# Second layer's conditioning: from one-row matmuls in the second block to multiply-and-sum on VectorE in the first, folded by one-column matmuls

## Chip, cores and metric

The kernel runs on one core of a Trainium2 chip. The metric is the device time of one execution in microseconds (us), the median of several runs. A difference under 0.2% (4.7 us here) can't be told from no change.

## What is computed

Three stacked blocks of a transformer-like model on one sequence of 256 tokens with 1024 features, all in f32. The second block has two layers, and each of them is steered by a conditioning vector:

```python
def ada_mod(cvec, w, b):
    m = jax.nn.silu(cvec) @ w + b
    return m.reshape(cvec.shape[:-1] + (N_MOD, cvec.shape[-1]))
# second_block, layer i
m = ada_mod(c, ada_w[i], ada_b[i])[:, None]
hn = modulate(rms_norm_2(h, norm1_g[i]), m[:, :, 0], m[:, :, 1])
if is_even or ctx_later:
    mc = ada_mod(c_ctx, ada_w[i], ada_b[i])
```

`ada_w[i]` is 1024x6144, 25 MB per layer; it meets one vector (layer 1) or two (layer 0, `c` and `c_ctx`). Layer 1 needs no `c_ctx`, because the context is not used after layer 0. After the attention or convolution part of each layer comes a mixture of 16 experts.

## The kernel before

All weights pass through `ring`, six slots of 2 MB in SBUF. `weight_chunks` fixes the order of the chunks once; SyncE (SP) issues the loads in that order, and the load of chunk n waits until chunk n-6 has been used. An engine waits for its chunk with `await_chunk`. The order of the work on each engine is written out by hand: `block1_pe`, `block1_dve` and so on for the first block, `even_pe`, `even_dve` for layer 0 of the second, then `moe_pe` and the rest. Engines wait for each other by named steps (`signals`, `after`). PSUM has eight banks; `claim` waits until the last reader of a bank is done, `lend` names that reader.

**Block 1.** Eight projections `in5, in0, in1, in4, in6, in2, in3, in7` (`dense_pe`, L647): 16 matmuls each, 128x512 outputs in two banks, tile 0 evacuated by ScalarE (ACT), tile 1 by VectorE (DVE) in `copy_acc` (L678). In between DVE runs `head_norm_dve` (L488 to L501) for queries and keys, which waits for GpSimd (POOL) once per norm. Then 64 attention units with the projections `gm` beside them, then the two branch products (`branch_a0, a1, b0, b1`), whose results DVE gates and adds (L1194 to L1198) after it has normalised the context (`norm_in_place_dve`, L466 to L471); then `out1_0, out1_1` with the residual on DVE (L860).

**Conditioning.** Each layer's `ada_w` is 12 chunks (pieces). `ada_rows_pe` (L950) uses the two columns of `spad`, padded with zeros to 32 columns, as the stationary operand, the weights as the moving one: 8 matmuls of 32x512 per piece, four column groups side by side. All 12 pieces of a layer add into one bank; `ada_rows_act` copies it, `ada_columns_pe` turns the rows into columns, `ada_columns_dve` adds the bias into `mod`, and `scales_dve` makes the scales. Layer 0's pieces run in block 1, layer 1's in the second block: two after `ev_glu0`, two after `ev_glu1`, two after `ev_q`, six in the first five steps of the attention `b2` (two in the first), and the columns in its step 8.

**Even layer.** `even_pe`: `ev_ctx`, the turn of `hx`, `gates_pe(0)`, `ev_own`, `ev_glu0`, `ev_glu1` (`dense_T_pe`, L662), `ev_q`, the turns of `hm0`, `kx`, `qx` (L561), then `attention_pe("b2")`. DVE runs the 31-tap convolution (`conv31`, L1485) on one channel tile between `ev_glu0` and `ev_glu1`, on two others in pieces up to and inside the attention, and the rotary steps (L1527 to L1543); POOL runs it on the fourth tile. Step 9 of the attention (`LN_AT`) sums the convolution's output on PE (L1408), once all tiles are done.

Of the kernel before, what the change touches and what calls it, by code (L numbers as in the profile page):

```python
# [210 lines left out]
def weight_chunks(A):  # L211
# [11 lines left out]
    ada = iter([(f"ada{l}_{i}", l, i) for l in range(2) for i in range(12)])  # L223

    def conditioning(n=1):
        for _ in range(n):
            name, l, i = next(ada)
            whole(name, A["ada_w_2"][l], 0, 8, 512 * i, 512 * i + 512)

    for i in IN_ORDER:  # L230
        whole(f"in{i}", w_in, 0, 8, 512 * i, min(512 * i + 512, 3864))
        conditioning(ADA_AFTER_IN.get(i, 0))
        if i == 1:
            whole("cmp_k", A["cmp_w1_k"][0], 0, 16, 0, 256)
            whole("cmp_v", A["cmp_w1_v"][0], 0, 16, 0, 256)
    for i in range(4):
        whole(f"gm{i}", w_in, 0, 8, 3864 + 512 * i, 3864 + 512 * i + 512)
        conditioning(4 if i < 2 else 0)
    whole("branch_a", A["w_branch_a"][0], 0, 4, 0, 1024)
# [48 lines left out]
def program(nc, A, out, planned):  # L288
# [12 lines left out]
    with ctx:  # L301
# [632 lines left out]
        spad_of = spad, view(2048, 8, C_WIDTH)  # L934
        ada_row = p1[:, :, KC:KC + 256], view(1280, 2, 256)
        ADA_BANK, GM_BANK = (5, 5), 3

        def ada_rows_pe(c):

            t_ = nc.tensor  # L940
            l, i = c // 12, c % 12
            name = f"ada{l}_{i}"
            await_chunk(t_, name)
            waits(t_, (act_s, f"spad{l}"))
            if i == 0:
# [8 lines left out]
        def ada_rows_act(l):
            nc.scalar.wait_ge(*pe_s.after(f"ada.r{l}"))
            nc.scalar.activation(ada_row[l], bank[ADA_BANK[l]][:, :].rearrange("p (t n) -> p t n", t=2), ACT.Copy).then_inc(*act_s.signals(f"ada.c{l}"))

        def ada_columns_pe(l):
            t_ = nc.tensor
            t_.wait_ge(*act_s.after(f"ada.c{l}"))  # L960
# [2106 lines left out]
```

## Time and profile before

| what | value |
|---|---|
| runs, us | 2337.26, 2338.75, 2340.25 (median 2338.75) |
| profiled execution, span of core 0 | 2336.8 us |
| PE busy | 1970.9 us, 84% |
| DVE busy | 595.7 us, 25% |
| mean granted PE clock | 0.930 |
| chain that ended last | PE 64%, DMA 32%, DVE 2% |

The profiler gives the span from the first to the last instruction; no time of that execution beyond it is shown, and it lies 2.0 us under the median of the three runs. In the trace every f32 matmul of the program is counted twice (16 matmuls in the code are "x32"). "Granted clock" 1.00 is 2.4 GHz, 0.50 is 1.2 GHz.

### The profile page before, as it was taken

Reading aid. Unit: us, or ns where it says so; the run is one execution under the profiler, and the core shown is the slowest. Engines: PE = TensorE matmul, PEld = TensorE weight load, DVE = VectorE, ACT = ScalarE, POOL = GpSimd, SP = SyncE. Lnnn points to the kernel's source line nnn. Section 1 sums busy time; section 2 is a strip of 40 time slices with the busy share of each in tenths; the row PEclk is TensorE's granted clock in tenths of the full one; section 3 lists DMA queues with packets and bytes.
Section 4 is the critical chain, followed back from the end, with each engine's and each line's share of the span. In section 5 each row is a group of like instructions: output and inputs, shape, how many; then the busy total and the mean of one; then the engine's idle time right before and its main releaser. Section 6 shows DMA issues by size and latency. Waiting matters only on the chain.

```text
span 2336.8 us, 30368 instructions
## 1 busy us (share of the span) xinstructions
PE 1970.9 (84%) x12645; PEld 1158.8 (50%) x12645; DVE 595.7 (25%) x1686; ACT 291.0 (12%) x750; POOL 131.9 (6%) x177
## 2 busy tenths in 40 slices
PE   8999999899666655699966556659999999999999
PEld 4444547465322222387532222224568854548874
DVE  1323336822000000022210000003634421334530
ACT  1023411331000000010200000001510001300000
POOL 0100004600000000000000000001200000010000
PEclk9999999999888788799997888889999999999999
DMA  9566446928999999996799999999234444324420
GB/s 358 203 236 244 164 162 226 385 74 350 425 426 426 426 426 426 405 257 226 293 424 426 427 426 426 426 424 346 79 110 144 144 137 169 108 72 144 160 111 18
DMA packets 191439, 634.48 MB, mean 272 GB/s; under 512 B 6529, under 2 KB 90641, under 8 KB 158840
## 3 DMA queue, kind: packets, MB, share of 16 engines
q1 hardware_dynamic: 186912, 623.78, 68.9%
q0 software_dynamic: 1504, 5.83, 0.7%
q10 hardware_dynamic: 2936, 3.66, 0.5%
q8 instruction: 61, 1.00, 0.2%
q14 instruction: 26, 0.21, 0.0%
HBM read 632.15 MB, written 1.09 MB: 271 GB/s over the span
## 4 chain that ended last, share of the span: by engine, by line
PE 64%; DMA 32%; DVE 2%; ACT 1%; issue 1%; POOL 0%; SPq 0%; ACTq 0%; DVEq 0%
DMA ring<-in_moe_w_down 32%; PE bank L662 17%; PE bank L647 17%; PE bank L2571 6%; PE bank L2048 4%; PE bank L999 3%; PE bank L747 2%; PE bank L713 1%; PE bank L950 1%; PE bank L738 1%; PE bank L2223 1%; PE bank L2032 1%; PE bank L1950 1%; PE bank L2527 1%; DVE arena L1485 1%; PE bank L561 1%
## 5 line engine op out<-in xcount | busy, mean ns | idle before, releaser
L2032 PE MATMUL bank<-ring,arena 128*32 128x256 f32 x3968 | 304.2, 462 | 183.7 <-DMA ring<-in_moe_w_up 111.2
L2032 PEld LDWEIGHTS bank<-ring,arena 128*32 128x32 f32 x3968 | 139.1, 128 | 335.8 <-DMA ring<-in_moe_w_up 146.0
L647 PE MATMUL bank<-ring,hT 128*128 128x512 f32 (+2 forms) x704 | 297.0, 579 | 5.0 <-DVE hT L2211 2.9
L662 PE MATMUL bank<-xn,ring 128*128 128x256 f32 x1280 | 276.6, 379 | 0.0
L662 PEld LDWEIGHTS bank<-xn,ring 128*128 128x128 f32 x1280 | 243.2, 190 | 33.1
L2048 PE MATMUL bank<-ring,arena 128*32 128x256 f32 x1984 | 162.1, 484 | 82.4 <-DMA ring<-in_moe_w_down 72.3
L647 PEld LDWEIGHTS bank<-ring,hT 128*128 128x128 f32 x704 | 132.8, 191 | 156.2 <-issue 153.8
L2048 PEld LDWEIGHTS bank<-ring,arena 128*32 128x32 f32 x1984 | 72.7, 133 | 159.4 <-DMA ring<-in_moe_w_down 88.4
L2571 PE MATMUL bank<-ring,arena 128*128 128x512 f32 x352 | 151.6, 592 | 0.0
L1841 DVE TENSOR_TENSOR arena<-arena,bank 128x256 f32<-128x256 f32 x32 | 13.5, 422 | 494.1 <-ACT arena L1902 494.1
L662 PE MATMUL bank<-hT,ring 128*128 128x256 f32 x512 | 111.3, 379 | 1.3 <-ACT arena L1353 1.3
L1902 ACT ACTIVATE arena<-bank 128x256 f32<-128x256 f32 x32 | 12.3, 384 | 772.6 <-PE bank L2032 772.6
L2571 PEld LDWEIGHTS bank<-ring,arena 128*128 128x128 f32 x352 | 66.8, 190 | 82.9 <-issue 82.3
L662 PEld LDWEIGHTS bank<-hT,ring 128*128 128x128 f32 x512 | 97.0, 190 | 15.4 <-issue 2.3
L1844 DVE TENSOR_TENSOR arena<-bank,arena 128x256 f32<-128x256 f32 x32 | 13.6, 425 | 253.9 <-PE bank L2048 253.9
L2621 DVE SCALAR_TENSOR_TENSOR arena<-arena,cols 128x256 f32<-128x256 f32 x176 | 71.5, 480 | 0.0
L999 PE MATMUL bank<-ring,hT 128*128 128x512 f32 x128 | 69.4, 635 | 0.4 <-ACT arena L1009 0.4
L510 POOL TENSOR_SCALAR stats<-stats 128x1 f32<-128x1 f32 (+7 forms) x34 | 7.7, 225 | 1093.5 <-DVE stats L410 451.4
L2609 DVE TENSOR_TENSOR arena<-bank,arena 128x512 f32<-128x512 f32 x44 | 30.4, 692 | 152.5 <-PE bank L662 140.8
L647 PE MATMUL bank<-ring,arena 128*128 128x512 f32 (+1 forms) x160 | 64.8, 562 | 2.9 <-ACT arena L579 2.9
L747 PE MATMUL bank<-arena,pT_buf 128*128 128x64 f32 (+1 forms) x408 | 63.4, 280 | 0.5 <-ACT pT_buf L770 0.3
L747 PEld LDWEIGHTS bank<-arena,pT_buf 128*128 128x128 f32 x408 | 57.7, 203 | 6.6 <-ACT p_buf L779 2.0
(409 smaller groups left out, 1857.3 us busy)
## 6 DMA issues: line engine op xcount, KB each, us to landing
ring<-in_moe_w_gate SPq DMA_DIRECT2D x62, 2048.0 KB, 26.4
ring<-in_moe_w_up SPq DMA_DIRECT2D x62, 2048.0 KB, 26.1
ring<-in_moe_w_down SPq DMA_DIRECT2D x62, 2048.0 KB, 26.2
ring<-in_ada_w SPq DMA_DIRECT2D x24, 2048.0 KB, 10.7
ring<-in_w_up SPq DMA_DIRECT2D x44, 1024.0 KB, 7.6
ring<-in_w_in SPq DMA_DIRECT2D x11, 2048.0 KB, 17.0
ring<-in_w_down SPq DMA_DIRECT2D x10, 2048.0 KB, 7.8
ring<-in_w_out SPq DMA_DIRECT2D x6, 2048.0 KB, 21.5
```

The lines of the kernel that those rows point to most:

```text
L561: ins = nc.tensor.transpose(bank[b][0:n, at:at + tokens], src(t), constant("ident", tokens)[:, 0:tokens])
L647: ins = t_.matmul(bank[b][:, 0:n], lhsT(k)[:, P * t:P * t + P], w[:, k, c0:c0 + n], start=(k == 0), stop=(k == kt - 1))
L662: ins = t_.matmul(bank[b][:, 256 * (j % 2):256 * (j % 2) + 256], w[:, k, P * j:P * j + P], rhs[:, k, :], start=(k == 0), stop=(k == 7), sk ...
L713: t_.matmul(score_bank(i, scores)[:, 0:u["keys"]], u["q"], u["k"], start=True, stop=True)\
L738: ins = t_.transpose(bank[6 + j % 2][0:n, P * k:P * k + P], p[:, P * k:P * k + n], ident)
L747: ins = t_.matmul(bank[j % 2][:, 0:v.shape[-1]], pT_buf[0:n, j % 2, P * k:P * k + P], v, start=(k == 0), stop=(k == len(u["v"]) - 1))
L999: ins = t_.matmul(bank[GM_BANK][:, :], hT[:, k, P * t:P * t + P], slot(name)[:, k, :], start=(k == 0), stop=(k == 7))
L2032: ins = t_.matmul(bank[4][32 * j:32 * j + 32, at:at + 256], xs_now[b][:, 4 * (c % 2) + k, :], w(k)[:, 256 * j:256 * j + 256], start=(c % 2 ...
L2048: ins = t_.matmul(bank[6][32 * j:32 * j + 32, 0:256], hidT[b][:, f % 2, 32 * (f // 2):32 * (f // 2) + 32], w(k)[:, 256 * j:256 * j + 256], ...
L2571: ins = t_.matmul(bank[b][:, :], actT[:, f, P * t:P * t + P], w[:, k, 512 * half:512 * half + 512], start=(f == 0), stop=(f == FF_TILES - 1))
L2609: v.tensor_tensor(up_buf[i % 2][:, 2 * t:2 * t + 2, 2:2 + S], bank[acc_banks(name) + t][:, :].rearrange("p (k s) -> p k s", s=S), by_token ...
L2621: ins = v.scalar_tensor_tensor(out=dst, in0=src, scalar=w, in1=dst, op0=ALU.mult, op1=ALU.add)
```

## The change

The 12 pieces of layer 1 are loaded during block 1 and leave PE. DVE multiplies the 8 rows of weights that a partition holds by the matching values of `c_silu` and adds them into one of six buffers of 512 columns in `ada_sum` (the tile `spare`): per piece one TENSOR_SCALAR (L997 of the changed kernel) and seven SCALAR_TENSOR_TENSOR (L1000), each of which waits for the one before. What remains is the sum over 128 partitions. `ada_fold_pe` does it for four pieces at a time: 16 matmuls with 128 columns of the sum as the stationary operand and a column of ones as the moving one (L1012), each giving 128x1. `ada_fold_dve` adds the bias. Fold 0 stands before projection `in6`, fold 1 before `branch_b0`, fold 2 after `gates_pe(0)`. The matmuls, the copy, the turn into columns and the `c_ctx` scale of layer 1 are gone, and the copy of `spad` with them.

```diff
+ADA_BY_DVE = {"in0": 1, "in1": 1, "cmp_v": 1, "in4": 1, "in6": 1, "in2": 1, "in3": 1, "branch_a": 1, "branch_b": 2, "out1_0": 2}
+ADA_BATCH = 4
...
+    def by_dve(name):
+        conditioning(1, ADA_BY_DVE[name])
...
-        conditioning(ADA_EVEN[i])
     whole("ev_q", ev, 0, 8, 0, 512)
-    conditioning(12 - sum(ADA_EVEN[:2]))
...
+        def ada_sums_dve(*pieces):
+            v = nc.vector
+            v.wait_ge(*act_s.after("c silu"))
+            for i in pieces:
+                name = f"ada1_{i}"
+                await_chunk(v, name)
+                if i >= 6:
+                    v.wait_ge(*pe_s.after(f"ada1.fold{(i - 6) // ADA_BATCH}"))
+                w, acc = slot(name), ada_sum[:, i % 6, :]
+                for k in range(8):
+                    if k == 0:
+                        ins = v.tensor_scalar(acc, w[:, k, :], c_silu[:, k:k + 1], None, ALU.mult)
+                    else:
+                        v.wait_ge(*dve_s.latest())
+                        ins = v.scalar_tensor_tensor(out=acc, in0=w[:, k, :], scalar=c_silu[:, k:k + 1], in1=acc, op0=ALU.mult, op1=ALU.add)
+                    ins.then_inc(*dve_s.signals(*([f"used {name}"] if k == 7 else [])))
+
+        def ada_fold_pe(m):
+            t_ = nc.tensor
+            claim(FOLD_BANK)
+            t_.wait_ge(*dve_s.after(f"used ada1_{ADA_BATCH * m + ADA_BATCH - 1}"))
+            for n in range(ADA_BATCH):
+                i = ADA_BATCH * m + n
+                for b in range(4):
+                    features = slice(b, 512, 4) if i // 2 in (3, 4) else slice(P * b, P * b + P)
+                    ins = t_.matmul(bank[FOLD_BANK][:, 4 * n + b:4 * n + b + 1], ada_sum[:, i % 6, features], constant("one"),
+                                    start=True, stop=True, skip_group_check=True)
+            ins.then_inc(*pe_s.signals(f"ada1.fold{m}"))
+            lend(FOLD_BANK, (dve_s, f"ada1.m{m}"))
...
+            ada_sums_dve(1)
             loaded(v, "rows")
...
             head_norm("k_norm_a", KA, 8, 1)
+            ada_sums_dve(2, 3)
             copy_acc("in4", in_dst[4], [1])
             head_norm("q_norm_b", QB, 8, 4)
+            ada_fold_dve(0)
+            ada_sums_dve(4)
             copy_acc("in6", in_dst[6], [1])
...
             scales_dve(0)
+            ada_sums_dve(7)
             for w in range(2):
                 if w == 1:
+                    ada_fold_dve(1)
+                    ada_sums_dve(8)
                     v.wait_ge(s_side2["ctx"], 16)
                     norm_in_place_dve("nctx", ctx_raw)
...
+            ada_sums_dve(9)
-            residual_dve("out1_0", 0)
+            residual_dve("out1_0", 0, after=lambda t: ada_sums_dve(10 + t))
             residual_dve("out1_1", 1)
...
             ins.then_inc(*pe_s.signals("cmp.gT"))
             lend(6, (act_s, "cmp.gTc"))
+            ada_fold_pe(0)
             project_and_condition(6)
...
             gates_pe(0)
+            ada_fold_pe(2)
...
-                if step < 12 - ADA_FIRST:
-                    ada_rows_pe(12 + ADA_FIRST + step)
-                elif step == ADA_COLUMNS:
-                    ada_columns_pe(1)
...
-                        sp.wait_ge(*pe_s.after(f"used {before}"))
+                        sp.wait_ge(*(dve_s if before.startswith("ada1") else pe_s).after(f"used {before}"))
```

Where it moves instructions (a row "x7" is seven of the kind; line numbers past 220 are higher in the changed kernel). **DVE between the key norm and `in6`**, before:

```order
L501 TENSOR_TENSOR arena<-arena,rows 128x512 [waits dve_steps] x2
L678 COPY arena<-bank 128x512 [waits pe_steps]
L488 TENSOR_TENSOR s_buf<-arena 128x1024 [waits act_steps,dve_steps]
L491 TENSOR_REDUCE stats<-s_buf 128x16 [waits dve_steps]
L494 TENSOR_TENSOR arena<-arena,stats 128x2x512 [waits pool_steps]
L501 TENSOR_TENSOR arena<-arena,rows 128x512 [waits dve_steps] x2
L678 COPY arena<-bank 128x512 [waits pe_steps]
```

and in the changed kernel:

```order
L507 TENSOR_TENSOR arena<-arena,rows 128x512 [waits dve_steps] x2
L997 TENSOR_SCALAR spare<-ring,stats 128x512 [waits landed1,act_steps]
L1000 SCALAR_TENSOR_TENSOR spare<-ring,stats,spare 128x512 [waits dve_steps] x7
L997 TENSOR_SCALAR spare<-ring,stats 128x512 [waits landed3]
L1000 SCALAR_TENSOR_TENSOR spare<-ring,stats,spare 128x512 [waits dve_steps] x7
L684 COPY arena<-bank 128x512 [waits pe_steps]
```

Pieces 2 and 3 stand between the key norm and the copy of `in4`. On **PE, ahead of `in6`**, the changed kernel has fold 0 behind the second turn of the compressed keys, and it waits for DVE:

```order
L1314 MATMUL bank<-const,p_buf 128x64 [waits act_steps]
L1314 MATMUL bank<-const,p_buf 128x64
L1012 MATMUL bank<-const,spare 128x1 [waits dve_steps,act_steps]
L1012 MATMUL bank<-const,spare 128x1 x15
L653 MATMUL bank<-ring,hT 128x512 [waits act_steps,landed4]
```

**DVE between `branch_a1` and `branch_b0`**, changed kernel; before, L1194 was followed at once by the context norm (the rows from L472 on):

```order
L1247 TENSOR_TENSOR arena<-bank,arena 128x512 [waits pe_steps]
L1020 TENSOR_TENSOR mods<-bank,cols 128x16 [waits pe_steps]
L997 TENSOR_SCALAR spare<-ring,stats 128x512 [waits pe_steps,landed0,act_steps]
L1000 SCALAR_TENSOR_TENSOR spare<-ring,stats,spare 128x512 [waits dve_steps] x7
L472 ISA s_buf,stats<-arena 128x1024 [waits dve_steps,loaded_ctx]
L472 ISA stats 128x1
L472 ISA s_buf,stats<-arena 128x1024 [waits dve_steps]
L472 ISA stats 128x1
L477 TENSOR_SCALAR arena<-arena,stats 128x1024 [waits pool_steps]
```

The bias of fold 1 (L1020, which waits for PE) and piece 8 now stand ahead of the context norm. **PE from the gates to `ev_glu1`**, before:

```order
L1343 MATMUL bank<-const,mods 32x128 x7
L647 MATMUL bank<-ring,hT 128x256 [waits dve_steps,act_steps,landed0]
...
L662 MATMUL bank<-hT,ring 128x256 x15
L950 MATMUL bank<-ring,arena 32x512 [waits act_steps,landed2]
L950 MATMUL bank<-ring,arena 32x512 x7
L950 MATMUL bank<-ring,arena 32x512 [waits act_steps,landed3]
L950 MATMUL bank<-ring,arena 32x512 x7
L662 MATMUL bank<-hT,ring 128x256 [waits act_steps,landed4]
```

and in the changed kernel:

```order
L1400 MATMUL bank<-const,mods 32x128 x7
L1012 MATMUL bank<-const,spare 128x1 [waits dve_steps,act_steps]
L1012 MATMUL bank<-const,spare 128x1 x15
L653 MATMUL bank<-ring,hT 128x256 [waits dve_steps,act_steps,landed0]
...
L668 MATMUL bank<-hT,ring 128x256 x15
L668 MATMUL bank<-hT,ring 128x256 [waits act_steps,landed2]
```

Fold 2 stands ahead of `ev_own`, and nothing stands between the two halves of `ev_glu`.

## Rows read from the trace of the kernel before

**Rows 1.** The page, part 1: busy us of each engine, share of the span.
```profile
PE 1970.9 (84%) x12645; PEld 1158.8 (50%) x12645; DVE 595.7 (25%) x1686; ACT 291.0 (12%) x750; POOL 131.9 (6%) x177
```

**Rows 2.** Timeline, PE, block 1: start us, us, engine, line, what [idle before].
```profile
89.52 0.46 PE L1260 MATMUL bank<-const,p_buf 64*128 64x64 f32 x4
...
288.54 27.71 PE L647 MATMUL bank<-ring,xn 128*128 128x512 f32 x64 [1.05 <-DVE scales L982]
```

**Rows 3.** Timeline, DVE, block 1 up to the end of the branches.
```profile
78.13 1.42 DVE L501 TENSOR_TENSOR arena<-arena,rows 128x512 f32<-128x512 f32 x2
...
303.38 1.22 DVE L466 CUSTOM_DVE_ANT_0 s_buf<-arena 128x1024 f32<-128x1024 f32 x1
...
312.92 0.69 DVE L1196 TENSOR_TENSOR s_buf<-bank,arena 128x512 f32<-128x512 f32 x1 [1.72 <-PE bank L647]
...
316.28 0.69 DVE L1196 TENSOR_TENSOR s_buf<-bank,arena 128x512 f32<-128x512 f32 x1 [1.94 <-PE bank L647]
317.01 0.69 DVE L1198 TENSOR_TENSOR arena<-arena,s_buf 128x512 f32<-128x512 f32 x1
```

**Rows 4.** Timeline, DVE, layer 1's short convolution: operations that wait for each other.
```profile
1067.23 0.35 DVE L2128 TENSOR_SCALAR arena<-arena,cols 128x256 f32<-128x256 f32 x1
1067.62 1.00 DVE L2130 SCALAR_TENSOR_TENSOR arena<-arena,cols 128x256 f32<-128x256 f32 x2
```

**Rows 5.** Groups by line, whole trace: x count | busy us, mean ns | idle before.
```profile
L2154 DVE SCALAR_TENSOR_TENSOR x_sb<-x_sb,stats,rows 128x1024 f32<-128x1024 f32 x2 | 2.5, 1278 | 0.0
L1414 PE MATMUL bank<-const,xn 128*128 128x1 f32 x16 | 1.9, 251 | 0.0
L1343 PE MATMUL bank<-const,mods 128*32 128x128 f32 x32 | 1.3, 278 | 0.0
L962 PE MATMUL bank<-const,arena 128*128 128x24 f32 x16 | 3.9, 329 | 0.0
L965 PE MATMUL bank<-const,arena 128*64 128x8 f32 x32 | 3.3, 274 | 0.0
```

**Rows 6.** Chain of waits, second block: start us, us on the chain, what.
```profile
382.75 3.57 PE bank L950 x32
...
417.83 3.57 PE bank L950 x32
...
467.55 2.84 PE bank L1408 x8
...
476.65 1.81 PE bank L1414 x16
```

**Rows 7.** Timeline, DVE, even layer up to the end of the convolution.
```profile
384.67 19.79 DVE L1485 SCALAR_TENSOR_TENSOR arena<-arena,cols 128x256 f32<-128x256 f32 x30
...
424.01 0.69 DVE L1543 TENSOR_TENSOR arena<-arena,stats 128x512 f32<-128x512 f32 x1 [0.43 <-POOL stats L513]
426.01 0.81 DVE L585 COPY arena<-bank 128x256 f32<-128x256 f32 x2 [1.30 <-PE bank L561]
...
430.70 0.69 DVE L810 TENSOR_REDUCE row_min<-bank 128x1 f32<-128x512 f32 x1 [1.44 <-PE bank L713]
431.43 3.95 DVE L1485 SCALAR_TENSOR_TENSOR arena<-arena,cols 128x256 f32<-128x256 f32 x6
...
452.66 2.59 DVE L1485 SCALAR_TENSOR_TENSOR arena<-arena,cols 128x256 f32<-128x256 f32 x6
```

**Rows 8.** Timeline, PE, attention b2, steps 8 and 9.
```profile
456.81 2.08 PE L713 MATMUL bank<-arena 64*128 64x512 f32 x4 [1.59 <-ACT p_buf L779]
```

**Rows 9.** Stretches: busy us and count per engine, granted PE clock, DMA share, GB/s.
```profile
430.00:448.00 18.00, 17.62 (x140) 7.64 (x140) 17.02 (x30) 4.78 (x12) 17.17 (x20) 1.00 1.05 386
448.00:456.00 8.00, 5.48 (x40) 3.21 (x32) 7.82 (x20) 3.06 (x9) 0.38 (x1) 1.00 1.07 423
456.00:468.00 12.00, 11.20 (x54) 9.34 (x55) 6.91 (x20) 6.05 (x16) 0.00 (x0) 0.50 0.90 375
600.00:650.00 50.00, 30.95 (x382) 14.86 (x378) 2.59 (x8) 0.77 (x2) 0.00 (x0) 0.83 1.01 426
```

More of the change, by code:

```diff
@@ L222, in weight_chunks, with conditioning @@
     w_in = A["w_in"][0]
[L223 to L227, printed above, removed]
+    ada = [iter([(f"ada{l}_{i}", l, i) for i in range(12)]) for l in range(2)]
+    def conditioning(layer, n):
+        for name, l, i in itertools.islice(ada[layer], n):
             whole(name, A["ada_w_2"][l], 0, 8, 512 * i, 512 * i + 512)
+    def by_dve(name):
+        conditioning(1, ADA_BY_DVE[name])
     for i in IN_ORDER:
         whole(f"in{i}", w_in, 0, 8, 512 * i, min(512 * i + 512, 3864))
-        conditioning(ADA_AFTER_IN.get(i, 0))
+        conditioning(0, ADA_AFTER_IN.get(i, 0))
+        if f"in{i}" in ADA_BY_DVE:
+            by_dve(f"in{i}")
         if i == 1:
@@ L235, in weight_chunks @@
             whole("cmp_v", A["cmp_w1_v"][0], 0, 16, 0, 256)
+            by_dve("cmp_v")
     for i in range(4):
         whole(f"gm{i}", w_in, 0, 8, 3864 + 512 * i, 3864 + 512 * i + 512)
-        conditioning(4 if i < 2 else 0)
-    whole("branch_a", A["w_branch_a"][0], 0, 4, 0, 1024)
-    whole("branch_b", A["w_branch_b"][0], 0, 4, 0, 1024)
+        conditioning(0, 4 if i < 2 else 0)
+    for w in "ab":
+        whole(f"branch_{w}", A[f"w_branch_{w}"][0], 0, 4, 0, 1024)
+        by_dve(f"branch_{w}")
     for i in range(2):
         whole(f"out1_{i}", A["w_out"][0], 0, 8, 512 * i, 512 * i + 512)
+        if i == 0:
+            by_dve("out1_0")
     def moe(l):
@@ L954, in ada_rows_act @@
[L954 to L958, printed above, removed]
+            ins.then_inc(*pe_s.signals(f"used {name}", *(["ada.r0"] if i == 11 else [])))
+        def ada_rows_act():
+            nc.scalar.wait_ge(*pe_s.after("ada.r0"))
+            nc.scalar.activation(ada_row, bank[ADA_BANK][:, :].rearrange("p (t n) -> p t n", t=2), ACT.Copy).then_inc(*act_s.signals("ada.c0"))
@@ L978, in scales_dve, with ada_fold_dve @@
+        def ada_fold_dve(m):
+            n = 4 * ADA_BATCH
+            nc.vector.wait_ge(*pe_s.after(f"ada1.fold{m}"))
+            nc.vector.tensor_tensor(mod[:, 1].rearrange("p v k c -> p (v k) c")[:, n * m:n * m + n, 0], bank[FOLD_BANK][:, 0:n],
+                                    col("ada_b_2", 48 + n * m, n), ALU.add).then_inc(*dve_s.signals(f"ada1.m{m}"))
         def scales_dve(l):
@@ L1015, in beside_pe @@
                 ada_rows_pe(ADA_STEPS[step])
-            for l, at in ADA_LAST.items():
-                if step == at + 2:
-                    ada_columns_pe(l)
+            if step == ADA_LAST + 2:
+                ada_columns_pe()
         def beside_act(step):
@@ L1100, in block1_act @@
                 a.activation(g, g, ACT.Sigmoid).then_inc(*act_s.signals(f"gm{i}.sigmoid"))
-            waits(a, (pe_s, "y.T3"))
-            a.activation(spad_of[1], spad, ACT.Copy).then_inc(*act_s.signals("spad1"))
             turn_evac("hctx", hctx_items, 0)
@@ L1422, in layer_norm_sums @@
                     ins.then_inc(*pe_s.signals("ln2"))
-            attention_pe("b2", units2, before=turned("kx", kx_items) + turned("qx", qx_items), also=beside_b2)
+            attention_pe("b2", units2, before=turned("kx", kx_items) + turned("qx", qx_items), also=layer_norm_sums)
             lend(LN_BANK, (dve_s, "ln y"))
```

81 lines of the change are left out of this document (37 added, 44 removed).

## The prediction

> **What bounds the kernel now.** I read the page first [rows 1], then the chain of waits for the stretches that the change touches, then the timelines of PE and DVE there. The page gives PE 84% and DVE 25% of the span: as a mean, the change moves work from the full engine to the idle one. The stages say more. Block 1 (0 to 352 us) is PE's: its projections follow each other without a gap. The stage from `ev_glu0` to the end of the convolution (383 to 462 us) is not: the chain of waits still names PE up to 421 us, with three pairs of conditioning pieces of 3.57 us on it [rows 6], but DVE works there almost without a gap too, from 384.67 on, and waits 0.43 and then 1.30 us only at 424 to 426 us [rows 7]. From 430.7 to 462 us DVE is the bound. The expert stages are bound by DMA (share 1.01 at 426 GB/s with PE 62% busy [rows 9]), but their stream restarts when PE frees the first slots, so a shift ahead of them moves the end by as much. The question is what PE gains in a stage that DVE bounds, and what the new work costs in a stage that PE bounds.
>
> **Price of a piece on DVE.** With operands in SBUF and each operation waiting for the last, the 256-wide TENSOR_SCALAR starts 0.39 us before the next one, and two SCALAR_TENSOR_TENSOR take 1.00 us, so one is 0.48 and the next starts 0.04 later [rows 4]. At 1024 columns one is 1.28 us [rows 5]; between the two, 512 columns take 0.75 us, 0.79 with the gap. The TENSOR_SCALAR at 512 I put at 0.52. A piece is 0.52 + 7 x 0.79 = 6.0 us, twelve are 72 us. Bounds: 5.5 us (0.69 us per operation, the time of the 512-wide L1198 in [rows 3], with the gap) to 6.5 us.
>
> A rule of the Trainium skill speaks against this part. The Vector Engine (DVE) Microarchitecture Reference, section "Points that are easy to get wrong", says that the scalar-tensor-tensor shape runs at half throughput with two SBUF sources that aren't bf16. The rows differ: 1024 columns in 1.28 us is near one column per ns [rows 5]. By the rows a piece is 6.0 us; by the rule it would be about 9.8, which is a rival below.
>
> **Price of a fold.** It is 16 matmuls with a fresh stationary operand of 128 columns, 32 in the trace's count. The nearest row is L1414, also one column against the ones: 16 in the trace's count take 1.81 us on the chain [rows 6], 0.113 each, because loading the stationary operand, not the one column, sets the pace. So a fold is 32 x 0.113 = 3.6 us of PE. The low bound is L1343 with 32 stationary columns, 1.3/32 = 0.04 each [rows 5], 1.4 us a fold; a strided fold could cost a little more than 3.6.
>
> **Block 1, what is added** (times on the clock of before).
> - Fold 0. DVE ends the key norm at 78.13 + 1.42 = 79.55 [rows 3], then pieces 2 and 3 to 91.6. PE is at the fold at 89.98 [rows 2]: 1.7 us of waiting and 3.6 of work, **+5.3**. Behind the waiting PE stand `in6` and all else. If DVE were fast enough, 3.6 would be left. The copies of `in4` and `in6` come late by 2 us at most; the other pair of banks is in use meanwhile, so this costs nothing.
> - Pieces 0, 1, 4, 5, 6, 7 lie in gaps of DVE that are longer than 5.5 us, or end within 0.6 us of the tile they delay: nothing, and 1 us each if the price were 7 us.
> - Fold 1. PE does it at 302.4, the end of `branch_a1` (288.54 + 27.71/2 [rows 2]), to 306.0. DVE waits for it, then sums piece 8 to 312.2, and only then normalises the context. From 303.38 to 317.70 DVE took 14.3 us for that norm and the four merges, of which 1.72 + 1.94 were waits for PE [rows 3], so its own chain is 10.7 us. It ends at 322.9 instead of 317.70, and `m` and `out1_0` wait for it: **+5.2**, 3.6 of them also PE's own. Here a wait is turned round: DVE is late now.
> - Pieces 9 to 11 have 6.9 us each beside the tiles of `out1` (27.7/4), 0.7 of it for the residual: just hidden.
> - Fold 2 stands on PE with nothing late: **+3.6**.
> - Loads: 25 MB more before 350 us. The chunks' places keep each weight some 5 us or more ahead of its use by my count of slots, but four loads in the first 100 us now wait for DVE: nothing, at most +3.
>
> Sum +14.1, between +6 (cheap folds) and +18.
>
> **Second block, what is removed.**
> - The three pairs on PE, 10.7 us. `ev_glu1` ends 3.6 us sooner, but DVE takes it only after its own 19.8 us of convolution [rows 7]. What is late next is DVE's rotary chain, which ends at 424.7 and gains only 0.2 us from an earlier `ev_q`; the waits behind it (1.30 us and the 1.44 us at 430.70 [rows 7]) shrink. `b2` could start 2.5 us sooner at full clock. But PE is then nearly idle from 410 to 424 us, so it will be at 1.2 GHz and do the last turns and the first scores at half speed, which takes some 1.5 us back: 1 to 2.5 us gained.
> - Six pieces inside `b2`, 10.7 us on PE at 3.57 a pair: hidden, since DVE's row minima and six convolution operations per step (3.95 us while POOL runs, 2.59 once it is done [rows 7]) set the step. What DVE gains at the start it keeps only in part, as more of its work falls under POOL's.
> - The turn into columns in step 8, about 3.5 us (half of 3.9 + 3.3 for both layers [rows 5]), stood on the chain between the scores at 456.81 [rows 8] and L1408 at 467.55 [rows 6]: gained in full.
> - What it costs. The granted clock was 1.00 while PE was 98% busy with the pieces (430 to 448), and 0.50 from 456 on, after 8 us with PE 69% busy [rows 9]. Without their 10.7 us the 17.62 busy us of 430 to 448 are 6.9, some 2 us in a full step of 4.5 us, so I take the clock as 0.50 through the steps up to 8. That hardly costs there, until the steps shorten to 3.3 us (3.8 us of PE work at half clock), and PE reaches the scores of step 8 at about 456.6 instead of 456.81. So L1408 ends 3.7 us sooner. If the clock were full, PE would wait only for the convolution at about 460 us, and the gain would be 8.8 us. PE at half clock is itself nearly always busy, and may get the full clock back a little sooner, so I take 4.5, between 3 and 8.8. The Trainium skill (TensorE: Matmul & The Clock Gate, Part 1) holds the slow clock for the default and activity for what releases it, which the stretches bear out.
>
> ACT's copies (0.6 us each) and one scale of 8 columns ran beside PE: nothing.
>
> **Sum:** +14.1 - 4.5 = **+9.6 us** on the profiled execution's 2336.8 us. That span lies 2.0 us under the median of the runs; on the median it gives 2348.4.
>
> **Rivals.**
> 1. *The removed work was on the path* (the other side). If PE, not DVE, sets the even stage, all of 10.7 + 10.7 + 3.5 us go, 25 us, against 14.1: 2338.75 - 11 = 2328. For it: the chain of waits names PE to 421 us. Against: DVE's unbroken busy time [rows 7]. It decides once DVE's gaps between 384 and 462 us, 3 to 4 us in sum now, are a third of what is removed. 8%.
> 2. *Folds at 0.04 us a matmul pass, clock kept.* +14.1 - 6.5 - 4.5 to 8.8: 2338 to 2342. For it: only one column streams. Against: L1414. 10%.
> 3. *The ring.* A load held up by DVE reaches PE late, or a late DVE tile stalls a bank: +4 more, 2353. 12%.
> 4. *Halved SCALAR_TENSOR_TENSOR.* 3.8 us more per piece: +7.6 at fold 0, +3.8 at fold 1, about +4 at `out1`: 2364. 3%.
>
> **Numbers.** The forecast has 67%, and its own range is 2343 to 2353. The range for 8 in 10 takes in most of rival 3 and the dearer half of 2: 2341 to 2355. Faster by over 0.2%: rival 1 and a little, 0.09. Within 0.2% (2334.1 to 2343.4): rival 2 and the low edge of the forecast, 0.13. Slower: 0.78.
>
> **What would show it.** PE waits for DVE ahead of fold 0, about 1.7 us; L1012 takes 3.6 us for 32 in the trace's count; SCALAR_TENSOR_TENSOR at 512 columns has a mean near 0.75 us; `out1_0` starts about 10.6 us later than before and `ev_own` 14; the granted clock is 0.50 between 430 and 455 us (on the old clock), with DVE still busy; the expert stages are unchanged in length. I am wrong if `ev_own` comes under 8 us later, or if L1408 comes over 9 us closer to it.

## The result, and the profile after

The changed kernel takes 2355.3 us, the median of 4 runs (2354.7 to 2356.1), against 2338.75 for the kernel before: ratio 1.0079, 95% interval [1.0067, 1.0091]. A fourth run of the kernel before took 6684.3 us and is left out of the median and of the ratio; with it the median is 2339.5. The change is slower by some 18 us by the ratio, by 16.6 by the medians and by 15.6 us by the profiled executions (spans of 2352.4 and 2336.8). The forecast was 2348.4: the sign was right, the size too small, and the result lies just above the range. The page of the changed kernel, part 1, to be read beside [rows 1]:

```profile
PE 1976.9 (84%) x12525; PEld 1176.7 (50%) x12525; DVE 663.1 (28%) x1780; ACT 289.8 (12%) x749; POOL 131.8 (6%) x177
```

PE has 120 matmul passes fewer (a pass is one matmul in the trace's count), and yet it is busy for 6 us more. That is the first sign that something runs slower, not only later. The timeline of PE in the changed kernel, around the three folds (start us, us, engine, line, what, idle before):

```profile
91.00 4.96 PE L1012 MATMUL bank<-const,spare 128*128 128x1 f32 x32 [1.53 <-DVE spare L1000]
95.83 16.05 PE L653 MATMUL bank<-ring,hT 128*128 128x512 f32 x32
...
308.80 5.57 PE L1012 MATMUL bank<-const,spare 128*128 128x1 f32 x32
314.24 16.08 PE L653 MATMUL bank<-ring,xn 128*128 128x512 f32 x32
...
375.83 7.03 PE L1012 MATMUL bank<-const,spare 128*128 128x1 f32 x32
382.72 9.13 PE L653 MATMUL bank<-ring,hT 128*128 128x256 f32 x32
391.69 27.79 PE L668 MATMUL bank<-hT,ring 128*128 128x256 f32 x128
```

The folds take 4.8, 5.4 and 6.9 us by the starts of what follows, and the products behind them are slow too: `in6` has 16.05 us, where the kernel before has 14.00:

```profile
89.91 14.00 PE L647 MATMUL bank<-ring,hT 128*128 128x512 f32 x32
```

Stretches of the changed kernel (busy us and count of PE, PEld, DVE, ACT, POOL; granted PE clock; DMA share; GB/s) show why:

```profile
91.00:95.80 4.80, 4.80 (x32) 4.80 (x33) 2.90 (x3) 0.00 (x0) 1.66 (x2) 0.73 1.05 387
95.80:98.00 2.20, 2.20 (x4) 1.17 (x5) 0.73 (x1) 0.00 (x0) 1.44 (x1) 0.50 1.05 387
...
314.20:318.20 4.00, 4.00 (x6) 1.86 (x7) 3.61 (x7) 0.00 (x0) 0.00 (x0) 0.50 1.05 393
375.80:382.70 6.90, 6.90 (x36) 6.87 (x33) 0.00 (x0) 0.53 (x2) 0.00 (x0) 0.80 0.01 2
382.70:386.00 3.30, 3.30 (x9) 2.67 (x10) 0.71 (x5) 0.00 (x0) 0.00 (x0) 0.50 0.00 0
```

In and behind every fold the granted clock falls from 1.00 to 0.50 (from 2.4 to 1.2 GHz); the kernel before had 1.00 at those places. DVE's part came out as priced. Its groups by line (x count | busy, mean ns of one | idle before), and its timeline behind fold 1:

```profile
L1000 DVE SCALAR_TENSOR_TENSOR spare<-ring,stats,spare 128x512 f32<-128x512 f32 x84 | 63.2, 752 | 3.0
```
```profile
314.41 0.18 DVE L1020 TENSOR_TENSOR mods<-bank,cols 128x16 f32<-128x16 f32 x1 [4.72 <-PE bank L1012]
314.52 0.48 DVE L997 TENSOR_SCALAR spare<-ring,stats 128x512 f32<-128x512 f32 x1
315.04 5.47 DVE L1000 SCALAR_TENSOR_TENSOR spare<-ring,stats,spare 128x512 f32<-128x512 f32 x7
320.66 1.23 DVE L472 CUSTOM_DVE_ANT_0 s_buf<-arena 128x1024 f32<-128x1024 f32 x1
```

A piece is 6.0 us, and from fold 1 to the last merge, which ends at 331.8, DVE waits 1.12 us for POOL and 0.54 for PE: the stage is DVE's. In the second block PE of the changed kernel idles before the turn of `qx`, then starts `b2` at half clock:

```profile
447.53 1.97 PE L567 MATMUL bank<-const,arena 128*128 128x128 f32 x8 [9.26 <-DVE arena L1586]
450.60 2.08 PE L719 MATMUL bank<-arena 64*128 64x512 f32 x4 [1.10 <-DVE arena L593]
...
484.04 1.96 PE L1453 MATMUL bank<-arena,const 128*128 128x256 f32 x8
485.93 1.13 PE L719 MATMUL bank<-arena 64*128 64x512 f32 x4
...
564.38 1.50 PE L2074 MATMUL bank<-spare,arena 128*32 128x256 f32 x24
```

The ledger, from starts on PE. "Later" is after minus before; both executions differ by -0.5 us already ahead of the first fold.

| stretch of PE | later at its end | of it here | predicted |
|---|---|---|---|
| fold 0: wait 1.5, work 4.8, `in6` slower by 2.1 | +8.0 | +8.4 | +5.3 |
| to the branches (a shorter half-clock spell in `b1`) | +6.5 | -1.5 | 0 |
| branches with fold 1 and piece 8, to `out1_0` | +14.1 | +7.6 | +5.2 |
| `out1` to the gates (pieces 9 to 11) | +14.1 | 0 | 0 |
| fold 2 6.9, `ev_own` slower by 2.0, to `ev_glu0` | +22.9 | +8.9 | +3.6 |
| `ev_glu0` to the first scores of `b2` | +21.0 | -1.9 | -1 to -2.5 |
| `b2` to the end of L1408 (L1453) | +15.6 | -5.4 | with the row above -4.5 |
| to the experts | +15.1 | -0.5 | 0 |
| the rest | +15.6 | +0.5 | 0 |

The second block gave back 7.9 us in all. The three stretches with a fold lost 24.9 where 14.1 were expected. The -1.5 of the second row is no effect of the change: in block 1 PE has a spell at half clock between 225 and 250 us whose place and length differ from execution to execution (before it is 0.56 and 0.75 from 230 to 240 us, in the changed kernel 0.66 from 240 to 245). Two profiled executions of one kernel, `e6_best` and `e11_best_again` below, differ by 3.2 us in that stretch.

### The profile page after: what moved, and what is told of

It reads as the page before. It is cut to its first block, busy times and chain, and to the rows that moved or that the text cites. A ratio compares the mean times of both kernels' runs of the same rounds, so it can differ in the third digit from the quotient of the medians.

```text
span 2352.4 us, 30217 instructions
## 1 busy us (share of the span) xinstructions
PE 1976.9 (84%) x12525; PEld 1176.7 (50%) x12525; DVE 663.1 (28%) x1780; ACT 289.8 (12%) x749; POOL 131.8 (6%) x177
## 4 chain that ended last, share of the span: by engine, by line
PE 61%; DMA 32%; DVE 4%; POOL 1%; issue 1%; ACT 1%; SPq 0%; DVEq 0%; ACTq 0%
DMA ring<-in_moe_w_down 32%; PE bank L668 16%; PE bank L653 16%; PE bank L2613 6%; PE bank L2090 4%; PE bank L1046 3%; PE bank L753 2%; DVE arena L1528 2%; PE bank L719 1%; PE bank L744 1%; PE bank L2265 1%; PE bank L2074 1%; PE bank L1992 1%; PE bank L2569 1%; PE bank L956 1%; PE bank L567 1%
## 5 line engine op out<-in xcount | busy, mean ns | idle before, releaser
L1000 DVE SCALAR_TENSOR_TENSOR spare<-ring,stats,spare 128x512 f32<-128x512 f32 x84 | 63.2, 752 | 3.0
```

The lines of the kernel that those rows point to most:

```text
L1000: ins = v.scalar_tensor_tensor(out=acc, in0=w[:, k, :], scalar=c_silu[:, k:k + 1], in1=acc, op0=ALU.mult, op1=ALU.add)
```

## Experiments

Times are medians, ratios are to the kernel before, measured beside each run. Single executions of one kernel spread over up to 0.5% here, so the stretches in the profiles carry the verdicts: "to the experts" is the time from the start of `ev_glu0` to the first product of the experts, 180.55 us before and 172.69 in the changed kernel.

**The folds with 128 columns.** `e1_wide`:

```diff
-ins = t_.matmul(bank[FOLD_BANK][:, 4 * n + b:4 * n + b + 1], ada_sum[:, i % 6, features], constant("one"),
+ins = t_.matmul(bank[FOLD_BANK][:, 4 * n + b:4 * n + b + 128], ada_sum[:, i % 6, features], constant("one").to_broadcast([P, 128]),
```

> The changed kernel, but the moving operand of every fold matmul has 128 columns of ones instead of one; each of the 16 writes 128 columns of the bank and the next one overwrites all but the first of them, so the values stay the same. Theory A, one-column matmuls let TensorE's granted clock fall: the three folds take 3.8 us each (4.8, 5.4 and 6.9 now), in6, branch_b and ev_own behind them lose their 2 us, the branches keep DVE's share of it, in all -3.1 -2.1 -5.0 = -10.2 us, 2345 us. Theory B, the fold's stationary operands (their loading, the strides) or the wait ahead set its price: nothing changes, 2355 us, granted clock under 1 behind each fold as now.

2350.5 us, ratio 1.0066 [1.0049, 1.0082]. PE's timeline, then the stretches of and behind each fold:

```profile
89.79 3.81 PE L1012 MATMUL bank<-const,spare 128*128 128x128 f32 x32 [1.54 <-DVE spare L1000]
93.44 13.90 PE L653 MATMUL bank<-ring,hT 128*128 128x512 f32 x32
...
305.80 5.68 PE L1012 MATMUL bank<-const,spare 128*128 128x128 f32 x32
311.31 13.90 PE L653 MATMUL bank<-ring,xn 128*128 128x512 f32 x32
...
372.30 5.79 PE L1012 MATMUL bank<-const,spare 128*128 128x128 f32 x32
377.93 7.07 PE L653 MATMUL bank<-ring,hT 128*128 128x256 f32 x32
```
```profile
89.80:93.40 3.60, 3.60 (x32) 3.60 (x33) 2.89 (x3) 0.00 (x0) 0.47 (x2) 1.00 1.06 389
...
311.30:315.00 3.70, 3.70 (x10) 1.73 (x10) 3.35 (x6) 0.00 (x0) 0.00 (x0) 1.00 1.05 391
...
377.90:381.00 3.10, 3.10 (x17) 2.74 (x16) 0.71 (x5) 0.00 (x0) 0.00 (x0) 1.00 0.00 0
```

With 128 times the columns the folds take no more time, and the clock stays at 1.00 at all three places: theory A. From the fold's start to the end of the product behind it, fold 0 gives back 3.3 us and fold 2 as much; in the branches only 0.5, since DVE sets that stage. The 7.1 us gained are less than the 10.2 expected, because folds 1 and 2 still take 5.5 us at full clock. What sets them apart from fold 0 is two pieces each whose stationary operand is read with a stride of four. The whole time shows less of the gain: the ratios of the two kernels (1.0066 and 1.0079) have intervals that overlap, and this profiled execution has a span of 2353.4 us, 1.0 more than the changed kernel's, because everything behind the start of the experts took 7 us longer in it. No run explains these 7 us; the other three executions have spans of 2346.6 to 2348.6.

**No wait ahead of the fold.** `e2_late0` moves `ada_fold_pe(0)` behind `project_and_condition(6)`, and its bias behind piece 5.

> The changed kernel with fold 0 behind in6 instead of ahead of it, so that PE does not wait for DVE there; still one-column matmuls. Theory A (the one-column matmuls lower the clock): only the wait of 1.5 us goes, the fold still takes 4.8 to 5.5 us and 2 us are lost behind it, 2353.8 us. Theory B (the idle wait ahead of fold 0 lowered the clock): the fold takes 3.6 us and nothing behind it is slow, -1.5 -1.2 -2.0, 2350.6 us.

2353.0 us, ratio 1.0086 [1.0066, 1.0107]; between the two forecasts the time alone says nothing. PE's timeline does:

```profile
102.14 4.44 PE L1012 MATMUL bank<-const,spare 128*128 128x1 f32 x32
106.51 1.65 PE L1324 MATMUL bank<-small,pT_buf 128*64 128x64 f32 x12
108.09 15.72 PE L653 MATMUL bank<-ring,hT 128*128 128x512 f32 x32
```

Without a wait ahead the fold is still slow (4.4 us), the short products behind it take 1.65 us (0.99 before) and `in2` 15.7 instead of 14.0. The wait is not what lowers the clock. The profiled execution is 5.4 us shorter than the changed kernel's, but 1.1 of it were there ahead of the fold and 1.7 come from a spell at half clock that it lacks in block 1, so its time decides nothing.

**Fold 2 in PE's idle time.** `e3_gap2` moves `ada_fold_pe(2)` ahead of `turn_pe("qx", ...)`, and the bias behind the last rotary step.

> The changed kernel with fold 2 ahead of the turn of qx, where PE waits 9.3 us for DVE, instead of ahead of ev_own. If that wait really is idle time of PE, the fold costs nothing there even at half clock (7 us), and ev_glu0 starts 8.9 us sooner: -8.9 us, 2346.4 us. Rival, fold and its DVE addition end up on the path to the attention: less than 5 us gained, over 2350 us. Rival, what follows ev_own was to be slow anyway: only the 6.9 us of the fold go, 2348.4 us.

2352.1 us, ratio 1.0077 [1.0058, 1.0096]. The fold took 7.2 us at half clock in the gap, PE still waited 2.21 us for DVE behind it, and `ev_own` with 7.01 us was at full clock again: the 8.9 us ahead of `ev_glu0` are gone. But 3.1 of them came back: 175.8 us to the experts, and 2.8 of these up to the end of the sum of the convolution, in which the full clock returned only now (L1453 2.62 us, starting 94.5 us behind `ev_glu0` where the changed kernel has 1.96 and 92.35). That the late return is the cause is argued, not shown. The runs show no gain over the changed kernel (1.0079); in the profiled execution the stretch from `in6` to the turn of `y` took 2.5 us more than in the changed kernel's, by a longer half-clock spell.

**No folds.** `e4_nofold` removes the three calls and lets `ada_fold_dve` copy the bias. It leaves out the sums over the partitions, so layer 1's conditioning is the bias alone; the 12 pieces are still loaded and summed.

> The changed kernel without its fold matmuls: layer 1's conditioning is left as the bias alone, the 12 pieces are still loaded and summed by DVE. Theory A (folds cost their work, the wait and the clock behind them): fold 0 gives back 8.4, fold 1 5.1 (the branches are then set by DVE with piece 8), fold 2 8.9 us, in all -22.4, 2333 us, under the kernel before. Theory C (the folds cost 3.6 us each as in the prediction and the rest of the loss is loads or DVE): -12.5, 2343 us.

2332.7 us, ratio 0.9983 [0.9969, 0.9996]. `ev_glu0` starts at 367.98 instead of 391.69, 23.7 us sooner, 1.1 of them already ahead of the place of fold 0, so 22.6 behind it: theory A's 22.4, not 12.5. So the whole loss of the first block is the folds and what hangs on them, except 2.4 us: from the turn of `y` to `out1_0` this kernel takes 38.1 us, the kernel before 35.7. That is piece 8 in DVE's chain. From `in6` to the turn of `y` it takes 194.2 us with pieces 0 to 7 on DVE; `e13_before_cols_late` and `e15_ln_wide`, which have none there, take the same 194.2 and 194.3.

**No stride on PE, a stride on DVE.** `e5_perm`, on top of `e1_wide` (`wk` takes the place of `w[:, k, :]` in both DVE operations):

```diff
+if i // 2 in (3, 4):
+    acc = acc.rearrange("p (b n) -> p n b", b=4)
...
+wk = w[:, k, :].rearrange("p (n b) -> p n b", b=4) if i // 2 in (3, 4) else w[:, k, :]
...
-features = slice(b, 512, 4) if i // 2 in (3, 4) else slice(P * b, P * b + P)
+features = slice(P * b, P * b + P)
```

> The kernel of e1_wide (128 columns of ones), and DVE writes the sums of pieces 6 to 9 in the order of the features, so that no fold reads its stationary operand with a stride of four. Theory S, the strided stationary operand is why folds 1 and 2 took 5.5 us against 3.7 for fold 0: both take 3.7 us, ev_glu0 starts 3.6 us sooner than in e1_wide, at 381.2 us. Rival, the place of the fold decides: 5.5 us remain. Rival on DVE: writing with a stride makes the operations of pieces 6 to 9 longer than 0.75 us, and piece 8 gives back part of what fold 1 gains.

2351.1 us, ratio 1.0063 [1.0047, 1.0079]. PE's timeline and DVE's for piece 8:

```profile
303.84 3.73 PE L1015 MATMUL bank<-const,spare 128*128 128x128 f32 x32
...
372.11 3.84 PE L1015 MATMUL bank<-const,spare 128*128 128x128 f32 x32
```
```profile
307.72 0.77 DVE L1000 TENSOR_SCALAR spare<-ring,stats 128x512 f32<-128x512 f32 x1
308.52 8.05 DVE L1003 SCALAR_TENSOR_TENSOR spare<-ring,stats,spare 128x512 f32<-128x512 f32 x7
```

Theory S: both folds fall to 3.6 us. The rival on DVE holds as well: a strided piece is 8.9 us instead of 6.0, and piece 8 takes back more than fold 1 gains: from the turn of `y` to `out1_0` it is 44.6 us against 42.8 in `e1_wide`. `ev_glu0` comes at 382.7, not 381.2, and that with 2.1 us less than `e1_wide` between `in6` and the turn of `y`. The runs show no gain over `e1_wide`. Here too the time behind the start of the experts is 5 us longer than in the changed kernel, unexplained.

**All of it together.** `e6_best`: `ADA_BATCH = 6`, the edits of `e1_wide` and `e5_perm`, the first fold behind `in2`, the second ahead of the turn of `qx`, and

```diff
-                    ada_sums_dve(8)
...
-            ada_sums_dve(9)
-            residual_dve("out1_0", 0, after=lambda t: ada_sums_dve(10 + t))
-            residual_dve("out1_1", 1)
+            ada_sums_dve(8)
+            residual_dve("out1_0", 0, after=lambda t: ada_sums_dve(9 + t))
+            residual_dve("out1_1", 1, after=lambda t: ada_sums_dve(11) if t == 0 else None)
```

> All that the runs point to: folds of six pieces instead of four, with 128 columns of ones and no stride; the first behind in2, the second ahead of the turn of qx where PE waits 9 us for DVE; piece 8 behind the evacuation of m, 9 and 10 beside out1_0 and 11 beside out1_1. From e4_nofold: its ev_glu0 at 368.0, plus 5.5 for the first fold (48 passes of 0.114), minus 2.4 for piece 8: 371.1 us, and the experts start 6.8 us sooner than in the kernel before (542.5 against 549.3): ratio 0.997, about 2332 us. Rival, the pieces beside out1 come late and stall its banks, or the second fold reaches into the attention: 3 us less gained, ratio 0.9985.

2337.0 us, ratio 1.0003 [0.9993, 1.0013]; the same kernel again, as `e11_best_again`:

> The kernel of e6_best once more, beside the two with filler: what of its 1.0003 is the place at which the half clock of b2 happens to end. ev_glu0 at 372 us +- 1; if that place varies between executions, the stretch from ev_glu0 to the experts differs from e6_best's 176.6 us by up to 4 us, otherwise it is the same within 0.5.

2337.7 us, ratio 1.0000 [0.9991, 1.0009]. The change repaired is as fast as the kernel before, not faster. The first block went nearly as expected (the fold 5.6 us, `ev_glu0` at 372.7, the strided pieces 8 and 9 hidden beside `out1`). In `e11_best_again` `ev_glu0` comes at 375.5, outside the 372 +- 1 that I expected, by the longer half-clock spell. The expected gain of 0.3% did not come: 176.6 and 176.5 us to the experts are 4 us more than in the changed kernel. PE was at half clock up to about 470 us, through the sum of the convolution.

**One column again.** `e7_best_onecol` is `e6_best` with `constant("one")` as the moving operand.

> The kernel of e6_best, but each fold matmul has one moving column again. Theory A (one-column matmuls lower the clock): the first fold takes some 8 us instead of 5.5 and in3 behind it 2 us more, so ev_glu0 starts 4 to 5 us later than in e6_best; the second fold is at half clock as its surroundings are and stays in the gap. Rival, with no wait ahead and no stride the one column costs nothing: as e6_best.

2340.8 us, ratio 1.0027 [1.0016, 1.0038]. The first fold and what stands behind it, in `e7_best_onecol` and then in `e6_best`:

```profile
121.17 5.79 PE L1015 MATMUL bank<-const,spare 128*128 128x1 f32 x48
...
127.19 16.91 PE L653 MATMUL bank<-ring,hT 128*128 128x512 f32 x32
```
```profile
122.15 5.62 PE L1015 MATMUL bank<-const,spare 128*128 128x128 f32 x48
...
127.91 14.00 PE L653 MATMUL bank<-ring,hT 128*128 128x512 f32 x32
```

With neither wait nor stride the one-column fold itself costs the same 5.7 us; the 2.9 us are lost behind it, in `in3`. In my expectation the fold was to be slow too: only part of that is so.

**Piece 8 where it was.** `e8_best_no_move` keeps the changed kernel's places of pieces 8 to 11.

> The kernel of e6_best, but piece 8 stays ahead of the context norm, 9 ahead of out1_0 and 10 and 11 beside it, as in the changed kernel. Theory D (piece 8 puts DVE on the path between the branches and out1): out1_0 starts 2.4 us later than in e6_best, as e4_nofold lost 2.4 us there against the kernel before. Rival, PE sets that stage once no fold stands in it: no difference.

2346.3 us, ratio 1.0045 [1.0030, 1.0061]. From the turn of `y` to `out1_0` 41.8 us against 35.7 in `e6_best`: 6.1 us more where 2.4 were expected: the piece, here a strided one of 8.8 us, is on the path.

**Filler in `b2`.** `e9_fill_b2` adds, to `e6_best`, matmuls that nobody reads beside the first five steps; `e10_fill_gap_b2` adds 16 more ahead of the turn of `qx`; `e14_fill_groups` is `e9_fill_b2` with the output rows at `32 * (i % 4)`, so in four column groups.

```diff
+t_.matmul(bank[LN_BANK][0:32, :], constant("ident")[:, 0:32], x[:, 0, 0:512], start=True, stop=True, skip_group_check=True)
```

> The kernel of e6_best with work that nobody reads beside the first five steps of b2: 8 matmuls of 32x512 per step (16 in the first), as many as the pieces that stood there in the kernel before. In e6_best PE was at half clock from 430 to 470 us and the sum of the convolution (128x256, x8) took 3.15 us at half clock from 467.15 on, 94.5 us behind ev_glu0. Theory H (the half clock of b2 costs time once DVE's steps shorten): with the filler the clock comes back by the fifth step, the sum starts 92.3 us behind ev_glu0 or less, where DVE's convolution ends, and the experts start 3 to 4 us sooner than in e6_best relative to ev_glu0 (176.6 there): ratio 0.9988. Rival (DVE sets b2 at either clock): no change, or slower, as PE's filler at half clock takes 3.6 us per step beside DVE's 4.5.

> As e9_fill_b2, and 16 more such matmuls between the second fold and the turn of qx, so that PE does not idle there either. Theory H: the clock is full through the turns of kx and qx and the first scores, b2 starts 1 to 1.5 us sooner than in e9_fill_b2, and step 9 comes no sooner than DVE's convolution allows: 0 to 1 us less than e9_fill_b2. Rival: the filler reaches past DVE's rotary step and delays the turn of qx by up to 1 us.

> e9_fill_b2 as it was meant: the 8 filler matmuls of a step go to four column groups side by side, as the pieces of the kernel before do (1.92 us for 8), where e9 put all into one group (7.05 us for 8). Theory H (the half clock of b2 costs e6_best time at its end): from ev_glu0 to the experts 173 us or less against 176.6 and 176.5 in e6_best and e11_best_again, ratio 0.9985. Rival (DVE sets b2 at either clock, and the clock at its end is chance): 175 us or more.

The first two failed as experiments (2365.7 and 2374.0 us, ratios 1.0114 and 1.0158): the filler was four times as long as the pieces it was to stand for, and PE became the bound. PE's timeline of `e9_fill_b2` and of `e14_fill_groups`, one step's filler in each:

```profile
468.32 7.05 PE L1448 MATMUL bank<-x_sb,const 128*32 128x512 f32 x16
```
```profile
451.63 1.92 PE L1448 MATMUL bank<-x_sb,const 128*32 128x512 f32 x16
...
462.47 2.08 PE L719 MATMUL bank<-arena 64*128 64x512 f32 x4 [1.59 <-ACT p_buf L785]
...
469.45 3.23 PE L1459 MATMUL bank<-arena,const 128*128 128x256 f32 x8
```

`e14_fill_groups`: 2338.3 us, ratio 1.0007 [0.9998, 1.0017], 176.3 us to the experts: no gain. Its clock was full from 439 to 461 us and then fell again, ahead of the sum. The filler held the clock for 20 us, and the sum starts 94.0 us behind `ev_glu0` instead of 94.5: in those steps DVE sets the pace at either clock. It did not hold it at the sum itself, so theory H, which speaks of the end of `b2`, is not refuted. The other traces speak for a price there: where the sum is at full clock (1.96 us: the changed kernel, `e1`, `e2`, `e4`, `e5`, `e7`, `e8`) the stretch to the experts is 171.2 to 173.7 us, where it is at half clock (2.6 to 3.2 us: `e3`, `e6`, `e11`, `e14`) 175.8 to 176.6. What moves the half clock onto or off the sum stays open, and with it whether the 4 us can be had at will.

**The turn into columns alone.** `e12_before_nocols` is the kernel before without `ada_columns_pe(1)`. It leaves that turn out, so layer 1's conditioning is the bias alone; the 12 pieces stay on PE.

> The kernel before, without the turn of layer 1's rows into columns in step 8 of b2 (24 matmuls in the trace's count); layer 1's conditioning is left as the bias alone, the 12 pieces stay on PE. The prediction took this turn at 3.5 us, gained in full, and the second block's whole gain at 4.5; the changed kernel gained 7.3 by the end of L1408's successor. Theory K (the turn itself and the half clock behind it are on the path, since DVE waits there): 3.5 to 4 us less from ev_glu0 to L1408, ratio 0.998. Rival (the convolution or the softmax of step 8 ends last): under 1 us.

2329.8 us, ratio 0.9966 [0.9953, 0.9979]. PE's timeline:

```profile
367.83 2.54 PE L662 MATMUL bank<-hT,ring 128*128 128x256 f32 x11
...
462.20 1.95 PE L1406 MATMUL bank<-arena,const 128*128 128x256 f32 x8
...
470.27 1.95 PE L1412 MATMUL bank<-const,xn 128*128 128x1 f32 x16
...
473.48 1.13 PE L713 MATMUL bank<-arena 64*128 64x512 f32 x4
...
541.35 1.50 PE L2033 MATMUL bank<-spare,arena 128*32 128x256 f32 x24
```

173.5 us to the experts against 180.55: 7.0 of the 7.9 us that the change gained in the second block come with this step alone, and the 12 pieces, 21.4 us of PE, are by the difference worth the remaining 0.9 (by the 171.2 us to the experts of `e8_best_no_move`, the shortest of these runs, 2.4). Of the 7.0, 4.2 are there at the start of the sum, 1.1 come in it, and 1.6 behind the one-column matmuls (L1412 here, L1414 before), where the scores are at full clock in this run.

**The turn moved, nothing removed.** `e13_before_cols_late`, on the kernel before:

```diff
-                elif step == ADA_COLUMNS:
-                    ada_columns_pe(1)
...
             turn_pe("o2", o_items, before=[(act_s, "b2.o15")])
+            claim(ADA_BANK[1])
+            ada_columns_pe(1)
```

with its bias and the scales behind DVE's part of `o2`.

> The kernel before with one step moved: layer 1's turn of rows into columns goes from step 8 of b2 to the place behind the turn of o2, where PE waits 2.87 us for ACT ahead of ev_out; DVE adds the bias and makes the scales there too. e12_before_nocols, which left the turn out, reached the experts 7.0 us sooner counted from ev_glu0. Theory K (the turn cost its 3.5 us of work plus the half clock behind it, and only where it stood): 3.5 us of work against 2.87 us of waiting, 0.7 us are given back: 6.3 us less than before, ratio 0.9973. Rival (the turn's few columns lower the clock wherever it stands): ev_out0 starts at half clock for longer and gives back 2 to 3 us more, ratio 0.9985.

2333.8 us, ratio 0.9980 [0.9970, 0.9990]. The wait ahead of `ev_out0` shrank from 2.87 to 0.39 us, 177.2 us to the experts: 3.4 gained. The turn itself is hidden in the wait at its new place. What is missing of e12's gain are 1.9 us up to the end of the sum, which was at half clock here (3.19 us), and 1.6 behind L1414, where the scores were at half clock again.

**The lesson at another place.** `e15_ln_wide` is that kernel with `bank[LN_BANK][:, t:t + P]` and `ones128` at L1414.

> The kernel of e13_before_cols_late with one more edit, at a place that the change did not touch: the sums of squares at L1414, 8 matmuls with one moving column, get 128 columns of ones, each group overwriting all but the first column of the one before. In e13 the scores behind them took 1.89 us instead of 1.13 and the stretch behind was at half clock for 4 us, as in the kernel before. Theory A (one-column matmuls let the granted clock fall): L1414 takes the same 1.9 us, the scores behind it 1.13, about 1.8 us less to the experts. Rival (the clock falls there for what stood before it, the idle times of b2): the scores stay at 1.9 us.

2331.3 us, ratio 0.9975 [0.9966, 0.9984]: faster than both kernels. PE's timeline in `e13_before_cols_late`, then in `e15_ln_wide`:

```profile
470.35 1.95 PE L1414 MATMUL bank<-const,xn 128*128 128x1 f32 x16
...
473.56 1.89 PE L713 MATMUL bank<-arena 64*128 64x512 f32 x4
```
```profile
469.92 2.05 PE L1414 MATMUL bank<-const,xn 128*128 128x128 f32 x16
...
473.18 1.13 PE L713 MATMUL bank<-arena 64*128 64x512 f32 x4
```

1.7 of the 3.4 us to the experts (173.8 against 177.2 in e13) are the scores and what follows them at full clock, as expected. The other 1.7 come at `ev_out0`, which starts at full clock too (20.8 us for its first 48 passes, 22.5 in e13); why, no run shows. By the runs alone (0.9975 and 0.9980) the two kernels can't be told apart.

Sixteen one-column passes do not lower the clock every time. In the 16 traces in which this step has one column the scores behind it are at half clock in eight and at full clock in eight (the changed kernel and `e12_before_nocols` among them). Where the sum of the convolution ahead of it was at half clock, all or in part, six of six show the fall (the kernel before, `e3`, `e6`, `e11`, `e13`, `e14`), and only `e15_ln_wide`, with the same half clock in its sum and 128 columns, does not. That is what this one trace adds to theory A. For the folds, with 32 or 48 passes, the evidence is firmer: between busy stretches at full clock all nine one-column folds (three each in the changed kernel and `e2`, two in `e3`, one in `e7`) are followed by 0.50, and none of the twelve with 128 columns is.

## Why the prediction was right, and where it failed

- **The price of a piece** held: 0.48 + 7 x 0.79 us, 0.752 as the mean of a SCALAR_TENSOR_TENSOR, bracketed by 256 and 1024 columns. The fourth rival is out: a piece takes 6.0 us, not 9.8. The Trainium skill (Vector Engine (DVE) Microarchitecture Reference, "Points that are easy to get wrong") has half throughput for this shape with two SBUF sources that aren't bf16; the trace, 0.752 us for 512 f32 columns, disagrees.
- **The pieces' cover** held: pieces 0 to 7 cost nothing (194.2 us with and without them, `e4_nofold`), nor do 9 to 11 (`out1` starts and ends 14.1 us later), and PE waits for no load between 89 and 362 us, so the third rival is out too.
- **The fold's price is the step that failed.** "So a fold is 32 x 0.113 = 3.6 us of PE" was right for fold 0 at full clock (3.65 us in `e1_wide`), and for nothing else. Two effects were missing. First, a stride of four in the stationary operand: 5.5 us instead of 3.6 for folds 1 and 2, of which the text said only "a little more". Second, the clock. The prediction asked what the clock would do in `b2` and never asked it at the folds, where the kernel before has it at 1.00; it put the products behind a fold at no loss at all. By `e1_wide`, half clock in and behind a fold cost 3.3 us at fold 0 and at fold 2, and 0.5 at fold 1, where DVE covers it. By `e5_perm` the stride cost 3.9 in sum. Together 11.0 us, less 0.2 of wait that was shorter than predicted: the distance between 24.9 and 14.1. So `ev_own` started 21.0 us later, not 14, and `out1_0` 14.1, not 10.6.
- The row that could have warned was in [rows 5] and [rows 6]: L1414, the row that I took the 0.113 from, is a one-column matmul, and the timeline of PE in the kernel before has the scores behind it at half clock (2.03 us, 1.13 otherwise):

```profile
476.52 1.95 PE L1414 MATMUL bank<-const,xn 128*128 128x1 f32 x16
...
479.73 2.03 PE L713 MATMUL bank<-arena 64*128 64x512 f32 x4
```

I took its duration and did not look at what followed it.
- **Fold 0's wait** (1.53 us, predicted 1.7) and **the turned wait at fold 1** (DVE late, piece 8 worth 2.4 us by `e4_nofold`) were right.
- **The second block** was undersized: -7.9 us instead of -4.5, within the 3 to 8.8 given. The idle PE, the half clock from 440 us on and DVE as the bound came as described, and the rival that PE's pieces were on the path is dead: they are worth 1 to 2.4 us. The term that was mis-sized is the turn into columns, put at 3.5 us: by `e12_before_nocols` it is 7.0, with the sum (3.05 against 1.95 us) and the scores behind L1414 (2.03 against 1.13) at full clock again. That the clock came back in time for them was not predicted, and in some of the later kernels it did not.
- The two misses partly cancel, by luck: +10.8 and -3.4, with -2.0 of difference between the two executions and +0.5 in the rest, make 15.6 out of 9.6 to within the rounding. By the runs the loss is 15.7 to 21.3 us; what lies above 15.6 no profile shows.

## What to carry over

Before moving a reduction to one-column matmuls, look at the products behind such a matmul in the trace, not only at its own duration: the same 16 matmuls with 128 columns of ones cost no more and kept the clock. Keep the stationary operand contiguous, and remember that moving the stride to the engine that writes it has a price as well. In a stage that another engine bounds, 21 us of matmuls were worth 1 to 2.4 us and one short step at the right place 7: find the step that ends last, and first try to move it.

## What the runs showed of the hardware

- One moving column or 128 against a 128x128 f32 stationary operand: 5.72 and 5.55 us for 48 passes, about 0.117 each. The granted clock is 1.00 behind the wide ones (twelve folds of 32 or 48 passes) and 0.50 behind the narrow ones (nine folds). Behind 16 one-column passes it is 0.50 in eight traces and stays at 1.00 in eight.
- A stationary operand read with a stride of four f32: a fold with half of its operands so takes 5.5 instead of 3.6 us, so a strided pass costs about 0.23 us.
- A SCALAR_TENSOR_TENSOR of 512 columns that writes and accumulates with a stride of 128 elements: 1.15 us instead of 0.78 from start to start.
- Eight 32x512 f32 matmuls take 1.92 us in four column groups side by side (`e14_fill_groups`) and 7.05 us in one (`e9_fill_b2`), both at a granted clock of 1.00.
